# A two-layer hybrid backbone: first projection in two token halves, and the last two expert rounds summed in one group of banks

### What does this kernel compute?

```python
xn = rmsnorm(x, norm1_g) * (1 + sc1x) + sh1x
yn = rmsnorm(y, norm1_g) * (1 + sc1y) + sh1y
px = split_cols(xn @ w_in)          # the first columns used are those of the mLSTM input u
py = split_cols(yn @ w_in)
...
x = x + g2x * moe(rmsnorm(x, norm2_g) * (1 + sc2x) + sh2x, ...)
# moe: for each expert e of a token
a = t @ w1[e]; b = t @ w3[e]
hid = silu(a) * b * gate
out = sum over e of hid @ w2[e]
```

### What was edited?

- `pu` is split by token half. The steps `puh` do half 0 of a column group, `pu` does half 1 into the other 256 columns of the same bank. Groups 0 and 1 are begun right after the transposes of half 0, in banks 6 and 7; then come the norm of the last tile, the transposes of half 1, `puh` of group 2, and `pu` of the three groups. In layer two the transposes of half 0 stand before the norm of tile 2 in the list, in layer one at its start before `puh`.
- `ret` of the last round but one in layer two leaves its four sums in the banks; the last round's matmuls add to them, and VectorE adds each bank to X once.
- The gate row of a round (`gsel`), formerly made by `y` in layer one, is a step of its own earlier in the list; `comb` of the first tile stands before the last `y` of layer one.
- GpSimd's clearing of W2R and of the pairs table at the start of layer two waits for the first group of `pu` and no longer for the last `y` of layer one. The rare dense path uses other banks.

```diff
--- before.py
+++ after.py
@@ -237,7 +237,11 @@
             for i in range(1, MOD_FIRST):
                 s += [("mod", l, i), ("modT", l, i - 1)]
             s += [("modT", l, MOD_FIRST - 1), ("modfin", l, 1)]
-        s += [("hT", l, 1, st, kp) for st in (0, 1) for kp in range(4)]
+        if l == 0:
+            s += [("hT", l, 1, 0, kp) for kp in range(4)]
+        s += [("puh", l, 0), ("puh", l, 1)]
+        s += [("norm", l, 1, tiles_q(l - 1)[-1])] if l else []
+        s += [("hT", l, 1, 1, kp) for kp in range(4)] + [("puh", l, 2)]
         s += [("pu", l, c) for c in range(ML_C)]
         s += [("pP", l, "B", t) for t in range(T)] + [("gates", l)]
 
@@ -301,33 +305,35 @@
         s += [("router", l, 1), ("rT", l, 1)]
         s += [("h2T", l, t, n) for t in (2, 3) for n in (0, 1)] + ([("xTe", l, 1)] if early else [])
         s += [("pfx", l, 1), ("oh", l, 1), ("gbc2", l), ("tot", l)]
-        s += [("xT", l, 0), ("slots", l), ("xg", l, 1), ("xg", l, 2), ("gdiff", l), ("ab", l, 0)]
+        s += [("xT", l, 0), ("slots", l), ("xg", l, 1), ("xg", l, 2), ("gdiff", l), ("gsel", l, 0), ("ab", l, 0)]
         s += [("yT", l, 0), ("xT", l, 1), ("y", l, 0), ("xg", l, 3), ("ys", l, 0)]
         s += [("ab", l, 1), ("xT", l, 2)]
         nr, sr = len(rounds(l)), stored_rounds(l)
         for e in range(1, nr):
             first = [("ab", l, e + 1)] if e + 1 < nr else []
             swap = RETURN[l] == 1 and e + 1 == sr
+            s += [("gsel", l, e)] if RETURN[l] > 1 or e < sr else []
             s += [] if swap else first
             s += [("yT", l, e)]
             s += [("ret", l, e - 1, t) for t in tq] if e - 1 >= sr else []
             s += [("comb", l, t) for t in tq] if e == nr - 1 and RETURN[l] > 1 else []
             s += [("xT", l, e + 2)] if e + 2 < nr else []
+            s += [("comb", l, tq[0])] if RETURN[l] == 1 and e == sr else []
             s += [("y", l, e)]
             s += [("xg", l, e + 3)] if e + 3 < nr else []
             s += [("ys", l, e)] if e < sr else []
-            s += first if swap else []
+            s += [("gsel", l, e + 1)] + first if swap else []
             s += [("rsend", l, e + 1)] if sr <= e + 1 < nr else []
             s += [("rseat", l, e + 2)] if sr <= e + 2 < nr else []
         s += [("dense", l)]
 
         for i, t in enumerate(tq):
-            s += [("comb", l, t)] if RETURN[l] == 1 else []
+            s += [("comb", l, t)] if RETURN[l] == 1 and i else []
             s += [("ret", l, nr - 1, t)]
+            if l < DEPTH - 1 and i == T - 1:
+                s += [("hT", l + 1, 1, 0, kp) for kp in range(4)]
             if l < DEPTH - 1 and i:
                 s += [("norm", l + 1, 1, tq[i - 1])]
-        if l < DEPTH - 1:
-            s += [("norm", l + 1, 1, tq[-1])]
     return s
 
 
@@ -379,8 +385,11 @@
             add(st)
         elif k == "hT":
             add(st)
+        elif k == "puh":
+            if st[2] >= 2:
+                add(("pu",) + st[1:])
         elif k == "pu":
-            add(st, ("w_u", l))
+            last_job_of_piece[("w_u", l)] = st
         elif k == "pz":
             add(st, ("w_z", l))
         elif k == "pP":
@@ -448,9 +457,12 @@
             add(st + (1,))
             for e in rounds(l)[st[2]]:
                 last_job_of_piece[("w2", l, e)] = st + (1,)
-        elif k in ("rsend", "ret"):
+        elif k == "rsend":
             add(st + (0,))
             add(st + (1,))
+        elif k == "ret" and st[2] == stored_rounds(l):
+            add(("ret", l, len(rounds(l)) - 1, st[3], 0))
+            add(("ret", l, len(rounds(l)) - 1, st[3], 1))
     job_at = {k: i for i, k in enumerate(jobs)}
     assert len(job_at) == len(jobs)
 
@@ -693,6 +705,8 @@
         over_ready = sem("over_ready")
         sent_full = [sem(f"sent_full_{i}") for i in range(2)]
         sent_free = [sem(f"sent_free_{i}") for i in range(2)]
+        pu_full = [sem(f"pu_full_{i}") for i in range(2)]
+        pu_free = [sem(f"pu_free_{i}") for i in range(2)]
         xg_loaded = [sem(f"xg_loaded_{i}") for i in range(3)]
         ys_stored = [sem(f"ys_stored_{i}") for i in range(2)]
         pair_loaded = [sem(f"pair_loaded_{i}") for i in range(T)]
@@ -710,13 +724,21 @@
         def sent(key):
             return key[0] == "xT" and key[2] < DIRECT
 
+        def aside(key):
+            return key[0] == "pu" and key[2] < 2
+
         def bank_of(key):
-            return bank[RING + key[3]] if sent(key) else bank[job_at[key] % RING]
+            return bank[RING + key[3]] if sent(key) else bank[RING + key[2]] if aside(key) else bank[job_at[key] % RING]
+
+        def dense_banks(l):
+            return [bank[RING], bank[RING + 1]] + [bank_of(("y", l, len(rounds(l)) - 1, n)) for n in (0, 1)]
 
         def full_of(key):
 
             if sent(key):
                 return sent_full[key[3]], key[1] + 1
+            if aside(key):
+                return pu_full[key[2]], key[1] + 1
             n = job_at[key]
             return full[n % RING], n // RING + 1
 
@@ -724,6 +746,8 @@
 
             if sent(key):
                 return sent_free[key[3]], key[1] + 1
+            if aside(key):
+                return pu_free[key[2]], key[1] + 1
             n = job_at[key]
             return free[n % RING], n // RING + 1
 
@@ -1144,7 +1168,7 @@
                     if l == 0:
                         link(pool.memset(WVT[:, :], 0.0))
                     else:
-                        pool.wait_ge(*full_of(("y", l - 1, len(rounds(l - 1)) - 1, 1)))
+                        pool.wait_ge(*full_of(("pu", l, 0)))
                     pool.memset(W2R[:, 0:1152], 0.0).then_inc(small_zero, 1)
                     if l == 0:
                         prepare_dram()
@@ -1562,16 +1586,30 @@
                             ins = flip(bank_of(s)[:, i * L + tt * P:i * L + (tt + 1) * P],
                                        XS[:, 2 * st + tt, kk * P:(kk + 1) * P])
                     ins.then_inc(full_of(s)[0], 1)
-                elif k in ("pu", "pz"):
+                elif k in ("puh", "pu"):
+
+                    key = ("pu",) + s[1:]
+                    st = 0 if k == "puh" else 1
+                    if k == "puh" and s[2] >= 2:
+                        open_bank(key)
+                    if k == "puh" and l == 0:
+                        pe.wait_ge(cols_ready, 1)
+                    pe.wait_ge(*loaded(("w_u", l)))
+                    for kp in range(4):
+                        pe.wait_ge(*free_of(("hT", l, 1, st, kp)))
+                    w = slot(("w_u", l))[:, 0:KD * ML_W].rearrange("p (k n) -> p k n", k=KD)
+                    for kk in range(KD):
+                        ins = pe.matmul(bank_of(key)[:, L * st:L * st + L], w[:, kk, s[2] * P:(s[2] + 1) * P],
+                                        HT[:, kk, L * st:L * st + L], start=st == 0 and kk == 0,
+                                        stop=st == 1 and kk == KD - 1)
+                    if st:
+                        ins.then_inc(full_of(key)[0], 1)
+                elif k == "pz":
                     open_bank(s)
-                    piece = ("w_" + k[1], l)
+                    piece = ("w_z", l)
                     pe.wait_ge(*loaded(piece))
-                    if k == "pu" and s[2] == 0:
-                        for st in (0, 1):
-                            for kp in range(4):
-                                pe.wait_ge(*free_of(("hT", l, 1, st, kp)))
                     w = slot(piece)[:, 0:KD * ML_W].rearrange("p (k n) -> p k n", k=KD)
-                    b0 = 0 if k == "pu" else c0
+                    b0 = c0
                     for kk in range(KD):
                         ins = pe.matmul(bank_of(s)[:, b0:TOK], w[:, kk, s[2] * P:(s[2] + 1) * P],
                                         HT[:, kk, b0:TOK], start=kk == 0, stop=kk == KD - 1)
@@ -1927,23 +1965,28 @@
                     if by_products:
                         pe.wait_ge(*pairs_in(l, t))
                     pe.wait_ge(home_ready, rsend_n[("rsend", l, e)])
+                    last = len(rounds(l)) - 1
                     for n in (0, 1):
-                        open_bank(s + (n,))
+                        key = ("ret", l, last, t, n)
+                        if e == stored_rounds(l):
+                            open_bank(key)
                         if by_products:
-                            pe.matmul(bank_of(s + (n,))[:, :], IDENT[:, :], pair_home(l, t)[0][:, 512 * n:512 * n + 512],
+                            pe.matmul(bank_of(key)[:, :], IDENT[:, :], pair_home(l, t)[0][:, 512 * n:512 * n + 512],
                                       start=True, stop=False)
                         pe.wait_ge(*free_of(("y", l, e, n)))
-                        pe.matmul(bank_of(s + (n,))[:, :], home_of(l, e, t), yo[:, 512 * n:512 * n + 512],
-                                  start=not by_products, stop=True).then_inc(full_of(s + (n,))[0], 1)
```

(46 more changed lines are left out.)

### Where does the old version spend its time?

The page is one execution under the profiler, slowest core; times in us unless marked ns, Lnnn a source line. Parts: engine busy times, 40 slices in busy tenths (PEclk is TensorE's granted clock), DMA queues, the critical chain, the costliest instruction groups (busy, mean ns, idle before and its releaser), DMA issues.

```text
span 1071.5 us, 12357 instructions
## 1 busy us (share of the span) xinstructions
PE 952.2 (89%) x4347; PEld 529.1 (49%) x4347; DVE 483.6 (45%) x1171; ACT 256.5 (24%) x618; POOL 180.7 (17%) x221
## 2 busy tenths in 40 slices
PE   2599989998979998899999997999998699588887
PEld 0256454655566546544454444747564464533332
DVE  0304752676776235424334453266467651512125
ACT  0302203435545113110010112031345340311100
POOL 3416110111000001311211106102011100121000
PEclk9899989999989999999999998899899899799899
DMA  7978222466800105668887483522466007669993
GB/s 253 343 223 218 79 79 78 158 236 243 296 13 2 40 1 214 219 249 313 320 335 294 189 323 122 191 79 79 142 243 246 1 4 311 275 244 416 417 375 119
DMA packets 70738, 213.73 MB, mean 199 GB/s; under 512 B 10794, under 2 KB 19266, under 8 KB 61460
## 3 DMA queue, kind: packets, MB, share of 16 engines
q1 hardware_dynamic: 58880, 187.81, 46.9%
q0 software_dynamic: 10624, 21.87, 6.7%
q10 hardware_dynamic: 1172, 3.24, 0.8%
HBM read 201.04 MB, written 23.41 MB: 209 GB/s over the span
## 4 chain that ended last, share of the span: by engine, by line
PE 75%; DVE 11%; DMA 4%; issue 4%; ACT 2%; POOL 2%; ACTq 1%; SPq 0%; DVEq 0%; POOLq 0%
PE bank L1882 15%; PE bank L1588 8%; PE bank L1792 8%; PE bank L1498 7%; PE bank L1906 7%; PE bank L1576 7%; PE bank L1736 4%; PE bank L1545 3%; PE bank L1669 3%; PE bank L1757 2%; PE bank L1647 2%; POOL ST L1141 2%; DMA BRANCH<-in_w_mod 2%; DMA RINGW<-in_moe_w 1%; PE bank L1655 1%
## 5 line engine op out<-in xcount | busy, mean ns | idle before, releaser
L1882 PE MATMUL bank<-RINGW,NA 128*128 128x512 f32 (+1 forms) x448 | 174.2, 614 | 18.1 <-issue 12.8
L1141 POOL TENSOR_TENSOR ST<-ST,RT 128x1 f32<-128x1 f32 (+4 forms) x46 | 51.4, 1117 | 453.5 <-DVE ST L2042 228.8
L1882 PEld LDWEIGHTS bank<-RINGW,NA 128*128 128x128 f32 (+1 forms) x448 | 69.0, 171 | 116.1 <-issue 116.0
L1588 PE MATMUL bank<-RINGW,H 128*128 128x512 f32 (+4 forms) x384 | 122.4, 480 | 0.0
L1588 PEld LDWEIGHTS bank<-RINGW,H 128*128 128x128 f32 x384 | 71.2, 198 | 50.2 <-issue 45.6
L2580 DVE SCALAR_TENSOR_TENSOR BRANCH<-BRANCH,bank 128x256 f32<-128x256 f32 x24 | 10.1, 421 | 174.8 <-ACT BRANCH L1468 174.8
L1792 PE MATMUL bank<-RINGW,H 128*128 128x512 f32 x192 | 83.2, 593 | 0.0
L1576 PE MATMUL bank<-H,RINGW 128*128 128x512 f32 (+1 forms) x192 | 74.2, 545 | 2.9 <-ACT H L1267 2.9
L1468 ACT ACTIVATE BRANCH<-bank 128x256 f32<-128x256 f32 x24 | 9.2, 384 | 246.6 <-PE bank L1882 246.6
L1204 POOL DMA_INDIRECT pairs<-BRANCH,IDX x21 | 21.3, 1016 | 222.8 <-DVE BRANCH L2606 206.6
L1498 PE MATMUL bank<-IDENT,BRANCH 128*128 128x128 f32 (+1 forms) x311 | 44.9, 292 | 15.3 <-DVE BRANCH L2329 10.3
(11 more groups left out here) (316 smaller groups left out, 1461.9 us busy)
## 6 DMA issues: line engine op xcount, KB each, us to landing
RINGW<-in_moe_w SPq DMA_DIRECT2D x56, 1024.0 KB, 10.8
RINGW<-in_w_mod SPq DMA_DIRECT2D x23, 2048.0 KB, 8.3
W2R<-in_moe_w SPq DMA_DIRECT2D x15, 1024.0 KB, 5.1
PROJ<-in_moe_w SPq DMA_DIRECT2D x11, 1024.0 KB, 8.3
RINGW<-in_w_out SPq DMA_DIRECT2D x4, 2048.0 KB, 9.1
WORK<-in_moe_w SPq DMA_DIRECT2D x8, 1024.0 KB, 15.6
RINGW<-in_w_in SPq DMA_DIRECT2D x4, 1536.0 KB, 13.6
pairs<-NA POOLq DMA_DIRECT2D x12, 512.0 KB, 5.1
```

The costliest lines, as they stand in the source:

```text
L1141: pool.tensor_tensor(r[:, 0:w], m[:, 0:w], POOL_HALF[:, 0:w], ALU.pow).then_inc(rstd_ready, 1)
L1588: ins = pe.matmul(bank_of(s)[:, 0:nn], HT[:, kk, t * P:(t + 1) * P], wv[:, kk, off:off + nn], start=kk == 0, stop=kk == KD - 1)
L1882: ins = pe.matmul(bank_of(s)[seats, :], XGT[n % 2][:, kk, seats], w[:, kk, :], start=kk == 0, stop=kk == KD - 1)
```

### What were the times without the change?

| what | value |
|---|---|
| time, median of 3 runs | 1082.48 us (1078.68 to 1082.88) |
| the profiled execution's own time | 1073.63 us |
| its span | 1071.5 us, granted clock 0.954 |
| TensorE busy | 952.2 us, 89% of the span |
| VectorE busy | 483.6 us, 45% |
| TensorE's share of the chain that ended last | 75% (VectorE 11%) |
| 641.50 to 649.00 us, between the layers | TensorE busy 1.94 us, granted clock 0.83 |
| 649.00 to 653.80 us | TensorE busy 3.65 us, granted clock 0.56 |
| 653.80 to 674.70 us | TensorE busy 20.83 us, granted clock 1.00 |
| 1062.90 to 1068.30 us, the last `ret` | TensorE busy 5.32 us, granted clock 0.69 |
| last `ret` but one, adds of VectorE (L2522) | 1053.85 to 1057.00 us, 4 adds of about 0.7 us |

### What did the forecast say?

TensorE was taken to bound the kernel, except where it idles for VectorE between the layers and at the end. Gains of 5.9 (or 4.3) and 5 us were put together as 10 us less: 1072 us, range 1066 to 1079.

### Did it help?

Run time went down by 1.2%.

| | before | after |
|---|---|---|
| first comparison, medians (4 runs each) | 1082.68 us | 1066.67 us (1063.08 to 1072.66) |
| ratio, 95% interval | | 0.988 (0.9834 to 0.9926) |
| second comparison, medians (23 and 12 runs) | 1081.29 us (1070.04 to 1087.94) | 1070.86 us (1061.76 to 1078.48) |
| ratio, 95% interval | | 0.9926 (0.9886 to 0.9966) |
| span of the profiled execution | 1071.5 us | 1060.9 us |

A forecast was written before the change was run, and what follows sets the result against it.

The forecast's parts named there:

- Between the layers: Transposes of half 0 to the projections' end, layer two: half projections fill TensorE's wait, 5.9 us less, 4.3 at low clock.
- The end: Last rounds of layer two: without VectorE's four adds, pair sums start earlier and the return ends near 1063.3: 5 us less.
- the two first half projections: Between the layers, after half 0 is evicted: 2 of 6 parts of 20.84 us, or 6.9 us, from 646.1 to 653.0.
- The later clearing of two buffers by GpSimd: Between the layers: evictions push both remaining norms back by 1.9 us, the later clearing gives 1.7 us back.
- Gate rows and the earlier pair sum: Steps moved earlier in the list: they lie in VectorE's idle time and bring nothing.
- The start of layer one: The beginning of layer one: stays within 1 us.
- The way to the other side: Later-loaded or cleared weights or bias tables and half-wide matmuls' unhidden weight loads cost more than won: 1090 us; slower, chance 0.04.
- Later stages shift with what triggers them: Stages after those the change acts on: they move with their triggers; no size of their own given.

The follow-up runs named there:

- idle time filled: The changed kernel with 26 extra transposes, their result unused, in TensorE's wait for the evictions of half 0; 1062.01 us in its one execution.

### Why was the prediction right, and where a term was off?

The forecast was 10 us less, 1072 us. Measured were 1066.67 against 1082.68 us in four executions each, and 1070.86 against 1081.29 us in 12 and 23 more, a ratio of 0.9926 (0.9886 to 0.9966). The main cause is that TensorE waits less for VectorE in two places. Between the layers it waits 2.87 us for the evictions of half 0, where it waited 5.48 and then 1.21 us; at the end its wait of 3.12 us is gone. The traces price both: 3.9 us between the layers and 4.8 us at the end, 8.7 us together. The forecast's two terms made 10.9 us, or 9.3 with a low clock between the layers, and were put together as 10.

- **The end: forecast 5 us, measured 4.8.** The reason given was that VectorE's four adds stand ahead of the pair sums and so hold the last evictions. With the shared banks alone put into the old kernel, the stage from the last second product to the last add fell from 12.8 to 8.0 us. Of the 4.8 us, 3.1 are TensorE's wait for those evictions, which is gone, and 1.6 lie in the last return matmuls: without the wait before them they took 3.69 us at a granted clock of 1.00, for 5.32 us at 0.69.
- **Between the layers: forecast 5.9 us, or 4.3 if the clock is low at first; measured 3.9.** The mechanism was right: with projections and transposes back in the old order, the stage took 31.2 us instead of 29.2. The mis-sized term is the two first half projections, put at 6.9 us, full clock being taken as the likeliest case. They took 8.83 us at a granted clock of 0.81, and 8.69 us in a second execution. In two other kernels with the same schedule there (one with the clearing put back, one with idle time filled) they took 7.14 us and the stage 27.5 us, 5.6 us less than before. So even at full clock the forecast was 0.3 us too good, and the low clock took 1.7 us of it (the forecast had priced it at 1.6); what decides which case comes stays open.
- **The later clearing of two buffers by GpSimd: forecast as 1.7 us given back to the norms.** It is, to the norms: the scaling of the last tile takes 0.75 us for 2.41. But it is not on the path of the whole change. With the clearing put back there, the scaling took 2.41 us again, and the transposes of half 1 still began 2.6 us after it had ended. Only without the overlap does it count, where the stage is 1.9 us shorter than before. The sum did not depend on it.
- **Gate rows and the earlier pair sum: forecast nothing, measured nothing.** Alone in the old kernel they gave a ratio of 0.9995 (0.9954 to 1.0037) and rounds of 11.40 us.
- **The start of layer one: forecast within 1 us.** From the transposes of half 0 to the end of the projection to u it took 26.2 us before and 26.1 in both traces of the change; there the half projections ran at a granted clock of 1.00.
- **The way to the other side, later loads and half-wide matmuls: it did not come.** A half-wide matmul instruction took 0.216 us, one of full width 0.434 (20.84 us for 48). The bias rows, whose load follows the clearing, began to load at 675 us instead of 656. The stretch behind, up to the first expert product, took 258.9 to 264.9 us in the four profiled executions with the late clearing and 260.7 to 264.3 us in the four with the early one, so no cost shows beyond the scatter.
- **Later stages shift with what triggers them: right for the work, not for single executions.** Between the end of the projection to u and the first expert product of layer two the first profiled execution of the changed kernel gained 5.4 us more, 4.6 of them TensorE's busy time for the same matmuls at a mean granted clock of 0.94 instead of 0.92; in the last rounds it lost 2.4. Neither belongs to the edit: a second execution of the same kernel took 264.9 us for the first stretch, where its first took 258.9 and the kernel before 264.3.

The 16.0 us between the medians of the first comparison are thus more than the stages give; the second, with more executions, agrees with them. The two traces of the changed kernel differ by 6.0 us in one stretch, so scatter can make up the rest; that it did in those four executions was not shown, since only one of them has a trace. It is also in part luck how near each single median lies to 1072 us: kernels whose executions scatter by 17 us can be placed by a sum of 10 us only on average.

### What carries over to other kernels?

When an engine idles for the last tile of a norm, start the next product on the tiles that are ready, into other columns of the same banks, and ask which wait then ends last: a second repair beside it (here the later clearing) may be worth nothing once the first is in. Sums that are accumulated anyway can stay in PSUM for another round, if the adds they save stand ahead of something that the end waits for. An effect of half a per cent in a program whose executions scatter by more is read from the stage in the trace, in several kernels that share it, and only then from medians.

### What was not expected of the hardware?

- VectorE's scaling of 128x1024 float32 took 0.75 us by itself and 2.41 us beside GpSimd's memsets of 1.06 and 0.95 us, in every execution with the early clearing. The Trainium skill (GPSIMD Engine Reference, Specifications) says that GpSimd shares its SBUF interfaces with VectorE, with contention for VectorE instructions in a two-port mode or with two SBUF inputs. The scaling has one tensor input, so by that rule it is slowed only if it ran in a two-port mode, which the trace does not name; the 1.66 us lost beside the memsets agree with the rule if it did.
- The same wait of TensorE brought a low clock or not. After 2.87 us of waiting the changed kernel ran the next 32 matmuls in 8.83 us, granted clock 0.81 over the stretch; after 2.86 us the kernel with the clearing put back ran them in 7.14 us, granted clock 1.00. The changed kernel ran them slowly in both of its traces, 8.83 and 8.69 us. The last expert product shows it too, on work that none of these edits touches: its 32 matmuls took 7.09 us in the kernel before after 2.01 us of waiting, and 8.78 us, granted clock 0.81 and 0.80, after 2.04 us in the kernel with only the shared banks and after 2.00 us in the one with the clearing put back. The Trainium skill (TensorE: Matmul & The Clock Gate, Part 1) says that the number of slow matmuls varies between runs of one kernel, with the phase of the clock gate at the kernel's start. The cases fit that but do not show it, as each pair above is of two kernels, and no kernel here has both after an equal wait in its own traces.
- Single executions of the kernel before took 1070.04 to 1087.94 us in one comparison. Profiled executions of all kernels had mean granted clocks from 0.946 to 0.963, and between the first traces of before and after the clock goes with most of what the edit does not explain: 4.6 of 5.4 us in the longest stretch are TensorE's busy time for the same matmuls.
